# A decoder layer on eight cores: splits moved behind PSUM reads, and one row of four of ten more units at 128 columns

**Trace summary.** How to read it: one execution, slowest core, us unless ns; L and a number is a source line. 1 busy time by engine, 2 the same in 40 slices (tenths; PEclk the granted TensorE clock), 3 DMA queues, 4 the chain that set the end, 5 groups by cost and what they waited for, 6 DMA issues and landing times.

```text
span 360.0 us, 10100 instructions; the slowest of 8 cores (350.5 to 360.0 us)
## 1 busy us (share of the span) xinstructions
PE 321.1 (89%) x4560; PEld 273.0 (76%) x4560; DVE 162.8 (45%) x297; ACT 77.2 (21%) x126; POOL 16.5 (5%) x29
## 2 busy tenths in 40 slices
PE   6999869998999999978949999999469899999892
PEld 2678769997888888867849798998457788877650
DVE  4493999230324337017292853233123363345362
ACT  4762312061220110022202372231000120001010
POOL 0011022500000000001000000001000000000000
PEclk9999898999999999998999999999996999999998
DMA  7999500999560726489899919999999999999101
GB/s 198 286 308 344 215 4 18 276 227 300 208 233 2 243 110 181 170 254 300 280 300 330 354 76 315 316 333 343 304 350 339 334 347 340 322 326 371 49 2 29
DMA packets 14122, 86.73 MB, mean 241 GB/s; under 512 B 1808, under 2 KB 1936, under 8 KB 4608
## 3 DMA queue, kind: packets, MB, share of 16 engines
q1 hardware_dynamic: 13088, 83.59, 70.1%
q0 software_dynamic: 848, 2.40, 3.4%
q10 hardware_dynamic: 144, 0.11, 0.1%
HBM read 85.80 MB, written 0.28 MB: 239 GB/s over the span
## 4 chain that ended last, share of the span: by engine, by line
PE 60%; issue 25%; DVE 10%; ACT 2%; DMA 2%; POOL 0%; POOLq 0%; DVEq 0%; ACTq 0%
PE ps L1118 14%; PE ps L940 10%; PE ps L942 10%; PE ps L941 9%; PE ps L1060 5%; DVE w_lo L661 3%; PE ps L1069 3%; PE ps L1003 2%; DMA raw<-in_stream 2%; PE ps L1168 1%; PE ps L1232 1%; ACT w_hi L543 1%; DVE S L740 1%; DVE mx L742 1%; PE ps L1113 1%
## 5 line engine op out<-in xcount | busy, mean ns | idle before, releaser
L940 PE MATMUL ps<-xw_hi,w_hi 128*128 128x512 f32 (+1 forms) x128 | 48.8, 381 | 4.5 <-issue 4.5
L941 PE MATMUL ps<-xw_lo,w_hi 128*128 128x512 f32 (+1 forms) x128 | 47.0, 367 | 0.0
L942 PE MATMUL ps<-xw_hi,w_lo 128*128 128x512 f32 (+1 forms) x128 | 47.0, 367 | 0.0
L1118 PEld LDWEIGHTS ps<-h,raw 128*64 128x64 f32 x1184 | 38.3, 141 | 7.2 <-issue 6.5
L1118 PE MATMUL ps<-xq,raw 128*64 128x66 f32 x1152 | 39.3, 228 | 4.8 <-issue 4.8
L661 DVE TENSOR_TENSOR w_lo<-raw,w_hi 128x2048 fp32r<-128x2048 f32 x10 | 22.9, 2292 | 45.4 <-ACT w_hi L543 45.0
L1118 PEld LDWEIGHTS ps<-xq,raw 128*64 128x64 f32 x1152 | 36.7, 142 | 8.6 <-issue 8.0
L1118 PE MATMUL ps<-h,raw 128*64 128x66 f32 x1184 | 40.1, 227 | 1.9 <-issue 1.9
L543 ACT ACTIVATE w_hi<-raw 128x2048 fp32r<-128x2048 f32 x10 | 19.1, 1914 | 75.2 <-DMA raw<-in_stream 49.9
L940 PE MATMUL ps<-w_hi,xw_hi 128*128 128x256 f32 (+1 forms) x96 | 29.1, 303 | 4.1 <-DVE HF L756 4.1
L940 PEld LDWEIGHTS ps<-xw_hi,w_hi 128*128 128x128 f32 x128 | 24.9, 194 | 9.4 <-issue 5.0
(11 more groups left out here) (173 smaller groups left out, 387.8 us busy)
## 6 DMA issues: line engine op xcount, KB each, us to landing
raw<-in_stream SPq DMA_DIRECT2D x73, 1024.0 KB, 9.7
x_raw<-in_xT SPq DMA_DIRECT2D x8, 256.0 KB, 7.4
x_tok<-in_xt SPq DMA_DIRECT2D x1, 2048.0 KB, 14.1
raw<-in_stream SPq DMA_DIRECT2D x4, 256.0 KB, 7.9
raw<-in_stream SPq DMA_DIRECT2D x2, 512.0 KB, 8.8
table<-lines_scratch POOLq DMA_DIRECT2D x8, 128.0 KB, 12.3
table<-lines_scratch POOLq DMA_DIRECT2D x4, 194.0 KB, 11.4
con<-in_consts SPq DMA_DIRECT2D x1, 369.5 KB, 11.0
```

What stands on the lines that cost most here:

```text
L940: pe.matmul(dst, w[0], m[0], start=first and i == 0, stop=False)
L941: pe.matmul(dst, w[0], m[1], start=False, stop=False)
L942: ins = pe.matmul(dst, w[1], m[0], start=False, stop=last and i == len(pairs) - 1)
L1118: ins = pe.matmul(per_query(bank_of(*FILLS[q]), 4)[HD * (t % 2):HD * (t % 2) + HD, t // 2, :], raw[SLOT[n]][:, at:at + HD], src[:, first + ...
```

**Starting point.**

| | us |
|---|---|
| three runs | 361.58, 361.97, 362.51 (median 361.97) |
| the profiled execution | 362.2 |
| its span, slowest core (4) | 360.0 |
| spans of cores 0 to 7 | 354.0, 355.4, 350.5, 357.4, 360.0, 354.9, 353.5, 357.4 |
| PE busy on core 4 | 321.1 (89%), 4560 loads and 4560 matmuls |
| a unit's transfer, issue to landing, median | 9.7 |
| DVE reads one part of F; one part of K1 or K2 (means) | 0.69; 1.08 |
| DVE, ACT busy on core 4 | 162.8 (45%), 77.2 (21%) |

**Reference program.**

```python
h = rms_norm(x, pre_mix_norm)
attn_cols, hg_cols, gate_cols = split(h @ w_in)
y_attn = attention_branch(attn_cols, rel_bias)     # 3 groups of 8 heads: dilations 1, 4, 16
y_hgrn = hgrn2_branch(hg_cols, lbs, hgrn_norm)     # gated linear recurrence, 4 heads
gates  = sigmoid(gate_cols)
merged = gates[0] * (y_attn @ w_branch_attn) + gates[1] * (y_hgrn @ w_branch_hgrn)
x = x + rms_norm(merged @ w_out, post_mix_norm)
h = rms_norm(x, pre_ffn_norm)
x = x + rms_norm(conv_ffn(h, w_up, conv_w, conv_b, w_down), post_ffn_norm)
```

**Change tried.** Four things: the low part of I0 is made ahead of the copy of the broadcast norm; all four parts of F are read before the first `forget`; the splits of K0,0 and V0,0 move one unit on in `SPLIT_AT`, behind the work for K2,1 and for Q0,1, on ACT and DVE alike; and the last row of the ten units BA, WO, Q2 and Q0 becomes wide.

```diff
@@ -196,7 +196,7 @@
 SPLIT_AT = {0: ("I", 0), 1: ("I", 1), AT["I", 1]: ("K1", 0), AT["K1", 0]: ("K1", 1), AT["K1", 1]: ("K2", 0), AT["K2", 0]: ("K2", 1),
-            AT["K2", 1]: ("K0", 0), AT["Q0", 0]: ("K0", 1), AT["Q0", 1]: ("V0", 0), AT["BH", 0]: ("V0", 1)}
+            AT["OG", 0]: ("K0", 0), AT["Q0", 0]: ("K0", 1), AT["K0", 1]: ("V0", 0), AT["BH", 0]: ("V0", 1)}
@@ -702,6 +702,7 @@
             run(dve.tensor_copy(causal[:, :], c("causal")))
+            low_part(AT["I", 0])
             dve.wait_ge(bcast_done, 1)
@@ -743,18 +744,21 @@
             for n in range(N_UNITS):
                 name, i = UNITS[n]
-                if n in SPLIT_AT:
+                if n in SPLIT_AT and n > 0:
                     low_part(SPLIT_AT[n])
...
-                if name in ("F", "K1", "K2", "K0"):
+                if n == AT["F", 0]:
+                    for h in range(HH):
+                        dve.wait_ge(unit_done, done(AT["F", h // 2], h % 2))
+                        tell(dve.tensor_tensor(HF[:, h, :], ps[:, bank_of(AT["F", h // 2], h % 2), :], rstd_b[:, :], ALU.mult),
+                             fill_read["dve"])
+                if name in ("K1", "K2", "K0"):
...
@@ -1105,7 +1109,7 @@
-                wide = (3,) if name == "U" and i < WIDE_UP else ()
+                wide = (3,) if name in ("BA", "WO", "Q2", "Q0") or name == "U" and i < WIDE_UP else ()
```

More of the change, by code:

```diff
@@ L754, in _ @@
                         dve.wait_ge(unit_done, done(n, j))
-                        if name == "F":
-                            tell(dve.tensor_tensor(HF[:, 2 * i + j, :], ps[:, b, :], rstd_b[:, :], ALU.mult), fill_read["dve"])
-                        elif name == "K0":
+                        if name == "K0":
                             tell(dve.tensor_tensor(K0[:, 2 * i + j, :], ps[:, b, 0:NEAR], rstd_b[:, NEAR0:], ALU.mult),
```

**Forecast.** PE, not the transfers, was taken to bound the kernel: 14.2 us off core 4's 360.0 gives 345.8, 9.8 off core 3's 357.4 gives 347.6. The slower plus 2.2 us outside the span makes 349.8 us, range 345.0 to 357.0.

**Outcome.** The kernel now needs 3.4% less time.

| | before | changed |
|---|---|---|
| runs beside each other | 361.58 to 362.51 us, median 362.02 | 349.01, 349.89, 350.47 us |
| ratio, 95% interval | 1 | 0.9662 (0.9632 to 0.9692) |
| the same on a second chip, more rounds, medians | 364.59 us | 350.57 us, 0.9633 (0.9581 to 0.9686) |
| spans of cores 3 and 4 in the profile | 357.4, 360.0 us | 345.0, 344.8 us |
| packets on queue 8; matmuls of PE | 36; 4560 | 35; 4480 |

The change takes 12 us off, 3.4%, and 349.9 us, the median of the three, stands where 349.8 had been forecast. Executions in which the cores of one die ran longer at a lower clock are left out of the times, ratios and mean spans, and as the profiled execution of the changed kernel was one of them (357.84 us, with a span of 355.6 on core 6), its rows are read on cores 3 and 4.

A forecast was written before the change was run, and what follows sets the result against it.

The forecast's parts named there:

- the four places: Where PE stood idle: at F, ahead of Q2, ahead of K0,1, and from BA to the norm.
- the clock: Half speed taken to go: 1.7 us at F on both cores; at K0,1 0.8 on core 4, 1.7 on core 3.
- B: Around Q2: K2,1 read ahead of K0,0's split, less Q2's wide rows; gain 2.7 us on core 4, 0.3 on core 3.
- rival 2: All half speed goes, so the kernel takes 345 us; chance 0.13.
- A: At F: waits for DVE's reads go, 4.1 us on core 4, 3.1 on core 3; half speed 1.7 more.
- C: At K0,1: 64 fewer instructions, stall shrinks 2.9 us on core 4, 1.5 on core 3; half speed 0.8 and 1.7 more.
- D: BA and WO: 4.3 us more work, but shorter waits for program packets; gain 2.0 us on core 4, 1.5 on core 3.
- 1: Packets of PE's program rule, the clock stays low, K0,1 loses 0.7 us, BA and WO even; 356.9 us, chance 0.22.
- 3: Width buys nothing: idle times at K0,1 and from BA on stay, ten wide units cost 7.2 us; 361.9 us, chance 0.06.
- 4: Slower: as 3, plus a new low clock from BA to the norm costing 1.7 us; 363.5 us, chance 0.04.

The follow-up runs named there:

- run 3: Changed kernel with DVE's order at F (low part of I0, reads of F) as in the kernel before; ratio 0.9726 to the kernel before.
- run 9: Changed kernel with the split of K0,0 back at K2,1, ahead of the reads of K2,1; 355.61 us, ratio 0.9793 to the kernel before.
- run 1: Changed kernel with all its moves but no new wide rows in BA, WO, Q2 and Q0; ratio 0.9945 to the kernel before.
- run 10: Changed kernel with the split of V0,0 back at Q0,1; 350.11 us, ratio 0.9675 to the kernel before.
- run 4: Changed kernel with wide rows only in BA and WO, Q2 and Q0 narrow; 354.34 us, ratio 0.9713 to the kernel before.
- run 6: Changed kernel with 64 more PE instructions at its start; ratio 0.9827 to the kernel before.
- run 7: Changed kernel with 256 more PE instructions at its start, a whole piece of program; ratio 1.0308 to the kernel before.
- run 8: Changed kernel with the split of K0,1 one unit sooner, ahead of the reads of K0,0; 351.07 us, ratio 0.9625 to the kernel before.
- run 11: Changed kernel with BA and WO narrow, Q2 and Q0 wide; 350.28 us, ratio 0.9668 to the kernel before.
- run 2: Kernel before with the ten units' wide rows and nothing moved; 358.5 us, ratio 0.9834 to the kernel before.
- run 5: The changed kernel itself once more, on another chip; ratio 0.9633 to the kernel before.

**Why the prediction was right, and where it was not.**

**The total** is right, 349.8 against 349.9 us, and the spans of the two cores it was made for are near: 345.8 and 347.6 forecast for cores 4 and 3, 344.8 and 345.0 seen. Its split is not. Averaged over the cores, the waits of the four places fell from 16.5 to 4.3 or 4.4 us, which less 7.2 us of work leaves 5. The other half is the clock: (1 - 0.961) x 357.7 x 2 = 28 us at half speed before, (1 - 0.981) x 345 x 2 = 13 after, half of the 15 us saved is 7. That is an upper estimate, as PE also stands idle within those stretches. I had allowed 3.0 us (1.7, 0.8 and half a microsecond in B) and 3.4 for it, and 11.2 and 6.4 for waits less work: the clock is the term that was mis-sized, and rival 2 was half true. So the closeness of the total is in part luck. Against the means of the cores the two errors go opposite ways, and the slowest core is another in each run (5, 3 and 0, with 346.8, 347.7 and 348.2 us), while only cores 3 and 4 were worked out.

**A.** The waits went as worked out, 3.4 to 0. The way there was not: the second part of I0 was to begin at about 48.6 us on core 4 and began at 50.66, as the low clock now falls ahead of it; by I1 the gain was there. The half speed of which I let 1.7 us go did not go on cores 3 and 4 (0.89 before and after); over all eight, what the clock cost from 31 to 62 us (one less the granted clock, times the length) fell from 3.2 to 2.2 us, and to 1.6 when the changed kernel ran again. Worth 2.2 to 3.9 us by run 3, against 5.8 and 4.8.

**B.** The mechanism holds, with `rs_diag` next (0.96 and 1.53 us ahead of line 1280 on cores 0 and 6). Missed in size: 2.7 us for core 4 was near the 3.1 us of mean span that run 9 showed, 0.3 for core 3 was not; there the wait before was 1.25 us where run 9 has 2.46.

**C.** That the move alone gives nothing was right (runs 1 and 10), and that 64 fewer instructions would (runs 4, 6, 7 and 8). The wait that remains is the split's, within 0.1 us. The clock went up nearly wholly at K0,1, where half had been taken: in the 26 us around K0,1 it cost 3.2 us before and 0.3 after, by the same measure.

**D.** The step that failed, by its size: 2.0 and 1.5 us, measured 0.7 in mean span and nothing in the ratio (0.9668 to 0.9675, with intervals of 0.5% each side). Core 4 gained 3.0 us from BA to the norm, but by the measure of the table it had stalls of 8.2 us before, where the mean was 6.4, and run 11 has it at an even trade (4.2 us of stalls for 4.3 of work) between the bounds of 3.0 and -4.3. The price of a wide row was right: a wide unit takes 2.59 us from start to start and a narrow one 1.89, half of 3.78, so 0.70 more where 0.72 had been taken.

**The rivals.** 1 (356.9 us) fell: the clock rose. 3 fell by run 2. The rule behind it, in the Trainium skill's page Runtime: NRT & Kernel Launch, Instruction fetch mechanics (a refill in blocks of 16 KiB or 256 instructions, whose crossing is mostly hidden), agrees with the trace in the size of the block, by run 7 and the 127 matmuls between stops. "Mostly" is right by count: PE stands for over 0.3 us, marked "issue", only 8 to 11 times on a core of the kernel before, with 36 packets. But what isn't hidden is dear here: 4.31 us in the row of run 11. 4 had waits that didn't shrink. They did. That narrow rows are less work for PE spoke against the wide ones, and it held, at 0.70 us a unit; the stalls outweighed it near K0,1 and matched it from BA on.

**What to carry to other kernels.**

A stall marked "issue", with full DMA queues and short matmuls, can be the engine waiting for its own program. Count loads and matmuls between two resumptions; if it is the same number each time, test with a few dozen instructions more at the start: the stall moves or vanishes, while the work stays. Fewer and larger instructions can then win though they take longer, but only where they turn a stall away, and a wait taken off beside one can come back as the program's (run 8).

Work out an average over the cores as well as the slowest core, and value the stretch at half clock behind each wait by itself: here it was worth as much as the waits less the added work.

**What was not expected of the hardware.**

- 142 matmuls of two columns took 30.29 us, 0.21 us each, where 36 of them behind more of the warming products took 4.14, 0.115 each; the kernel's first unit came behind them at 0.63 us a product instead of 0.40 (timeline of line 945 on core 3 in runs 6 and 5). In run 6 the granted clock from 14.8 to 20 us was 0.68. In run 7, too, the first products took 0.63 us each, up to 41 us, while the profile has the granted clock at 1.00 from 35 to 45 us; what slowed PE there is not shown.
- The stall in a program's piece is nowhere in the list of who waited for whom. It showed only as "issue" and as an interval of 126 or 127 matmuls. On cores 1, 5 and 6 of the kernel before, the row at K0,1 even names DVE's split as what ended it; that was V0,0's, done 0.09 to 0.93 us before PE went on, and run 1, where it stands elsewhere, has the stall all the same.
- Part A brings a new stall of 1.9 us at 63 us on one to three cores a run, where PE now reaches a query unit sooner; no core has it in the kernel before or in run 3:

```profile
63.04 1.18 PE L1122 MATMUL ps<-xq,raw 128*64 128x66 f32 x33 [1.87 <-issue]
```

That is core 1 of the changed kernel; its cause was not found. It isn't the end of a piece of program: in run 6, where the pieces end 64 instructions sooner, it stands ahead of the same unit, with 1.87 us on core 3.
